# Relative bias of the near keys: rows stored 128 times in DRAM and read with a shorter pitch, in place of mirroring products

## The edit

The row of each head is stored 128 times in DRAM (8 x 128 x 384 numbers), and partition p is read at 127 + 383 p within each head's block, which is copy p of the row at offset 127 - p. So `bias8` arrives in the right order and the flipped identity, the four products and the four copies out of PSUM go. In SyncE's queue the store moves from ahead of the first modulation weights (`ada1`) to behind the chunk `("ri", 0)`, and the read moves behind `("ri", 1)` and two more chunks of modulation weights (`ada2`). TensorE waits for neither any more; VectorE waits for the read where it waited for the copies.

```diff
@@ -119,7 +119,7 @@
     wide = [at(O_X + 4096 + 1024 * i, SEQ) for i in range(2)]
     pT = [at(O_X + 6144 + 1024 * i, NT, P) for i in range(2)]
     vT = wide[1]
-    flip, upto = at(O_X + 7168, P), at(O_X + 7168 + P, P)
+    upto = at(O_X + 7168, P)
     chosen = [at(O_X + 4096 + HALF * i, HALF).bitcast(BF16) for i in range(2)]
     lbr = at(O_X + 6144, 2, RW)
     lb, one_lb = lbr[:, 0, :], lbr[:, 1, :]
...
@@ -183,7 +183,7 @@
     pp = [ctx.enter_context(nc.psum_tensor(f"pp{i}", [P, 1024], F32)) for i in range(4)]
     bank = [pp[i // 2][:, (i % 2) * HALF:(i % 2 + 1) * HALF] for i in range(8)]
 
-    bias_d = nc.dram_tensor("bias_rows", [NH, 384], F32, kind="Internal").ap()
+    bias_d = nc.dram_tensor("bias_rows", [NH, P, 384], F32, kind="Internal").ap()
     x_d = T["x"].rearrange("(t p) d -> t p d", p=P)
     w_in, w_ada = T["w_in"], T["w_ada"]
 
...
@@ -477,8 +475,6 @@
         sp.dma_start(rb_sb[:, :], T["rel_bias"]).then_inc(const_loaded, 16)
         sp.dma_start(bk_sb, T["bucket_steps"]).then_inc(const_loaded, 16)
         load_x(range(3, NT))
-        sp.wait_ge(brow_ready, 1)
-        sp.dma_start(bias_d, brow).then_inc(stored, 16)
         load(*[("ada1", k) for k in range(5)])
         sp.dma_start(valid[:, :], T["tile_valid"]).then_inc(valid_loaded, 16)
         load(("ada1", 5), ("first", 0), ("ada1", 6), ("ada1", 7), ("first", 1), "kv", "uq")
...
@@ -490,9 +486,12 @@
         for part in range(2):
             sp.dma_start(late_rows[part][0:97:32, :], T["b_ada"][:, (2 + 2 * part) * D:(4 + 2 * part) * D].rearrange("o (s c) -> (o s) c", s=4)).then_inc(row_bias_loaded, 16)
         load(("ada2", 0), ("ri", 0))
+        sp.wait_ge(brow_ready, 1)
+        sp.dma_start(bias_d, brow.unsqueeze(1).broadcast_to([NH, P, 384])).then_inc(stored, 16)
+        load(("ri", 1), *[("ada2", 2 * k) for k in range(1, 3)])
         sp.wait_ge(stored, 16)
-        sp.dma_start(bias8[:, :, :], bass.AP(bias_d.tensor, 0, [[1, P], [384, NH], [1, 256]])).then_inc(bias_loaded, 16)
-        load(("ri", 1), *[("ada2", 2 * k) for k in range(1, KD)])
+        sp.dma_start(bias8[:, :, :], bass.AP(bias_d.tensor, P - 1, [[383, P], [384 * P, NH], [1, 256]])).then_inc(bias_loaded, 16)
+        load(*[("ada2", 2 * k) for k in range(3, KD)])
         load(*[name for name, _, _ in late])
         sp.wait_ge(ring_used, used(("gate", KD - 1)))
         load(*[("ada2", 2 * k + 1) for k in range(6)])
...
@@ -549,8 +548,6 @@
             pool.tensor_tensor(kT_lo, k_raw, kT_hi.bitcast(F32), ALU.subtract).then_inc(k_lo_ready, 1)
 
         keys_rest()
-        link(pool.memset(flip, 0.0))
-        pool.affine_select(out=flip, in_=flip, compare_op=ALU.not_equal, fill=1.0, base=1 - P, pattern=[[1, P]], channel_multiplier=1).then_inc(consts_ready, 1)
         pool.affine_select(out=upto, in_=ones[:, :], compare_op=ALU.is_ge, fill=0.0, base=0, pattern=[[1, P]], channel_multiplier=-1).then_inc(consts_ready, 1)
 
         pool.wait_ge(lb_ready, 1)
...
@@ -745,9 +742,6 @@
         act.activation(rq_tok, bank[6], ACT.Silu).then_inc(silu_done, 1)
         act.wait_ge(ring_used, used(("rg", 1)))
         act.activation(rg_tok, bank[5], ACT.Silu).then_inc(silu_done, 1)
-        for j in range(4):
-            act.wait_ge(bias_full, j + 1)
-            act.activation(bias8[:, 2 * j:2 * j + 2, :], bank[j].rearrange("p (h j) -> p h j", h=2), ACT.Copy).then_inc(bias_ready, 1)
         for e in LATE[8:12]:
             split_hi(act, e)
         act.wait_ge(cum_ready, 1)
...
@@ -1077,17 +1071,12 @@
                 pe.wait_ge(ri_read, 4)
                 turn4(bank[7], [sg[:, OWN, h * P:(h + 1) * P] for h in range(RH)]).then_inc(rec_turned, 1)
         pe.wait_ge(ri_read, NT)
-        pe.wait_ge(consts_ready, 5)
-        pe.wait_ge(bias_loaded, 16)
+        pe.wait_ge(consts_ready, 4)
         pe.wait_ge(rows_added, 1)
-        for j in range(4):
-            pe.matmul(bank[j], flip, bias8[:, 2 * j:2 * j + 2, :], start=True, stop=True).then_inc(bias_full, 1)
         pe.wait_ge(silu_done, 1)
         turn4(bank[6], [rq_tok[:, h * P:(h + 1) * P] for h in range(RH)]).then_inc(rec_turned, 1)
 
         def gate_chunk(k):
-            if k == 0:
-                pe.wait_ge(bias_ready, 4)
             for x, e in enumerate(chunks[("gate", k)]["pieces"]):
                 hi, lo = use(e, 2, HALF)
                 for y in range(2):
...
@@ -1531,7 +1520,7 @@
         dve.wait_ge(chosen_ready, 1)
         forbid()
         place(7)
-        dve.wait_ge(bias_ready, 4)
+        dve.wait_ge(bias_loaded, 16)
         dve.tensor_tensor(bias8[:, :, :], bias8[:, :, :], score[:, SEQ - 256:SEQ].unsqueeze(1).broadcast_to([P, NH, 256]), ALU.add).then_inc(near_ready, 1)
 
         def recurrence_out(part):
```

More of the change, by code:

```diff
@@ L223, in emit @@
     root_ready = sem("root_ready")
-    bias_ready = sem("bias_ready")
     h_hi_ready = sem("h_hi_ready")
@@ L262, in emit @@
     ring_used = sem("ring_used")
-    bias_full = sem("bias_full")
     cqt_full = sem("cqt_full")
```

## The computation

```python
def dsa_attention(q, k, v, qi, ki, wi, rel_bias):
    ...
        dist = pos_q[None, :, None] - idx
        valid = dist >= 0
        bias = rel_bias[t5_bucket(jnp.maximum(dist, 0))].astype(jnp.float32)
        ...
        s = jnp.einsum('bqgrd,bqkgd->bqgrk', qg, ksel).astype(jnp.float32) * attn_scale + bias
...
    g_attn, g_rec = jnp.split(jax.nn.sigmoid(gates), 2, axis=-1)
    mixed = (g_attn * y_attn + g_rec * y_rec) @ w_out[layer]
    x = x + g1 * mixed
    ffn = (jax.nn.silu(h2 @ w_ffn_gate[layer]) * (h2 @ w_ffn_up[layer])) @ w_ffn_down[layer]
```

## Baseline

| what | value |
|---|---|
| time, median of 3 | 477.42 us (477.38 to 479.17) |
| the profiled execution's own time | 475.67 us |
| span of its slowest core | 474.0 us |
| TensorE (PE) busy | 408.2 us, 86% |
| VectorE (DVE) busy | 334.7 us, 71% |
| ScalarE (ACT) busy | 252.8 us, 53% |
| GpSimd (POOL) busy | 88.3 us, 19% |
| DMA | 96.99 MB, mean 205 GB/s |
| the chain that ended last | PE 65%, DVE 11%, DMA 11%, ACT 7%, issue 4% |

### Profiler output for the unedited kernel

The page is one execution under the profiler, slowest core; times in us unless marked ns, Lnnn a source line. Parts: engine busy times, 40 slices in busy tenths (PEclk is TensorE's granted clock), DMA queues, the critical chain, the costliest instruction groups (busy, mean ns, idle before and its releaser), DMA issues.

```text
span 474.0 us, 5679 instructions; the slowest of 8 cores (465.4 to 474.0 us)
## 1 busy us (share of the span) xinstructions
PE 408.2 (86%) x2163; PEld 310.4 (65%) x2163; DVE 334.7 (71%) x498; ACT 252.8 (53%) x349; POOL 88.3 (19%) x75
## 2 busy tenths in 40 slices
PE   0176599999999999998899897887997999998983
PEld 0053288678877766776577786656676888886762
DVE  0275265997799998346699946664785977988884
ACT  1754164486721302139776537553653867776772
POOL 1000130000156580239296300000000000000000
PEclk9989579999999999999999999998996999999999
DMA  8988933902012732578460099980865599999951
GB/s 200 318 287 242 290 138 91 333 22 89 1 51 80 301 108 84 145 247 285 166 208 17 0 308 323 338 319 0 307 236 214 188 313 322 335 334 341 324 237 44
DMA packets 23553, 96.99 MB, mean 205 GB/s; under 512 B 1899, under 2 KB 5086, under 8 KB 17382
## 3 DMA queue, kind: packets, MB, share of 16 engines
q1 hardware_dynamic: 23526, 96.63, 61.2%
HBM read 96.09 MB, written 0.54 MB: 204 GB/s over the span
## 4 chain that ended last, share of the span: by engine, by line
PE 65%; DVE 11%; DMA 11%; ACT 7%; issue 4%; POOL 1%; SPq 1%; DVEq 0%; ACTq 0%
PE pp L883 17%; PE pp L885 16%; PE pp L884 16%; DMA region<-in_w_ffn_down 5%; DVE rounded L454 4%; DMA region<-in_w_ada 3%; PE pp L1177 2%; DMA region<-in_b_ada 2%; ACT rounded L446 2%; PE pp L1035 2%; PE pp L878 2%; PE pp L1133 1%; PE pp L911 1%; PE pp L1117 1%; DMA region<-in_w_out 1%
## 5 line engine op out<-in xcount | busy, mean ns | idle before, releaser
L883 PE MATMUL pp<-rounded,rounded 128*128 128x512 f32 (+2 forms) x404 | 163.6, 405 | 11.1 <-DVE rounded L454 3.0
L884 PE MATMUL pp<-rounded,rounded 128*128 128x512 f32 (+2 forms) x404 | 156.9, 388 | 0.0
L885 PE MATMUL pp<-rounded,rounded 128*128 128x512 f32 (+2 forms) x404 | 156.7, 388 | 0.0
L454 DVE TENSOR_TENSOR rounded<-region,rounded 128x1024 fp32r<-128x1024 f32 (+1 forms) x110 | 129.9, 1228 | 29.3 <-ACT rounded L446 29.0
L446 ACT ACTIVATE rounded<-region 128x1024 fp32r<-128x1024 f32 (+1 forms) x118 | 115.6, 1023 | 55.1 <-PE pp L885 19.1
L883 PEld LDWEIGHTS pp<-rounded,rounded 128*128 128x128 f32 x404 | 77.4, 192 | 41.6 <-issue 17.4
L885 PEld LDWEIGHTS pp<-rounded,rounded 128*128 128x128 f32 x404 | 77.4, 192 | 15.8
L884 PEld LDWEIGHTS pp<-rounded,rounded 128*128 128x128 f32 x404 | 77.6, 192 | 15.1 <-issue 1.4
L1462 DVE TENSOR_SCALAR_CACHE_REDUCE region<-region,ss 128x1024 bf16<-128x1024 f32 x32 | 40.9, 1279 | 1.1
L878 PE MATMUL pp<-ident,region 128*128 128x128 f32 x114 | 17.8, 307 | 12.7 <-DVE region L1336 9.9
L454 POOL TENSOR_TENSOR rounded<-region,rounded 128x1024 fp32r<-128x1024 f32 x8 | 19.8, 2489 | 40.6 <-ACT rounded L446 40.6
(11 more groups left out here) (239 smaller groups left out, 506.4 us busy)
## 6 DMA issues: line engine op xcount, KB each, us to landing
region<-in_w_ada SPq DMA_DIRECT2D x24, 1024.0 KB, 9.3
region<-in_w_in SPq DMA_DIRECT2D x17, 1024.0 KB, 5.9
region<-in_w_gate_up SPq DMA_DIRECT2D x16, 1024.0 KB, 7.0
region<-in_w_ffn_down SPq DMA_DIRECT2D x11, 1024.0 KB, 12.6
region<-in_w_gate_up SPq DMA_DIRECT2D x8, 768.0 KB, 9.0
region<-in_x SPq DMA_DIRECT2D x9, 512.0 KB, 8.9
region<-in_w_out SPq DMA_DIRECT2D x4, 1024.0 KB, 14.0
region<-in_w_branch_rec SPq DMA_DIRECT2D x2, 1024.0 KB, 15.4
```

The lines of the kernel that those rows point to most:

```text
L454: engine.tensor_tensor(p["lo"], p["raw"], p["hi"].bitcast(F32), ALU.subtract).then_inc(lo_dve if name == "dve" else lo_pool, 1)
L883: pe.matmul(out, ah, bh, start=start, stop=False)
L884: pe.matmul(out, ah, bl, start=False, stop=False)
L885: return pe.matmul(out, al, bh, start=False, stop=stop)
```

## On the chip

The kernel now needs 0.69% less time.

The changed kernel takes 474.25 us (473.82 to 475.8, 7 executions) where the kernel before takes 477.52 us (477.25 to 479.17): a ratio of 0.9931, with a 95% interval of 0.9912 to 0.995. Measured a second time, on another chip, it is 475.67 against 478.17 us, 0.9951 (0.9929 to 0.9972). Medians are of all executions, ratios and mean spans of the fast ones alone (those in which neither die ran longer at a lower clock); one later group of runs fell on a chip where most cores were granted only 0.90 to 0.93 of the clock, and there the text compares dies, or pairs of cores, that all kept at least 0.944.

A forecast was written before the change was run, and what follows sets the result against it. The prediction took TensorE to bound the kernel where the mirroring products stand. 477.4 us less 2.2 us is 475.2 us; with perhaps a little more from the earlier ScalarE, it forecast 475.1 us, between 473.6 and 477.0.

The forecast's parts named there:

- a term priced at nothing: Added traffic, a 1.57 MB store and the bias-row read around 150 us: no cost, DMA engines being busy for 0.44.
- Gate products 2.2 us sooner: After the silu, without mirroring products and copies: gate products start near 228.7 us in place of 230.88, 2.2 us less.
- All of it reaching the end: From the gate products to the kernel's end: loads behind are released by TensorE's progress, so the whole 2.2 us arrives.
- No gain from the head of the queue: Store moved from ahead of the first modulation weights: no gain, since those are in before TensorE asks for them.
- The strongest way to a slower kernel: Around 150 us, the 1 KB-row read delays modulation weights, TensorE waits some 5 us: about 480.2 us; slower by over 0.5%: 0.09.

## Afterwards

### Why the prediction named the right time by a sum that did not hold

The prediction was 475.1 us, between 473.6 and 477.0: 2.2 us less because the gate products behind the mirroring products start sooner, all of it reaching the end, and nothing for the added traffic or the new order of the queue. The time came to 474.25 us, 0.9931 (0.9912 to 0.995) of the kernel before, and on a second chip to 475.67 us, 0.9951 (0.9929 to 0.9972). The time lies in the range; two terms of the sum do not hold.

That the number came out is luck: of the 2.2 us that the products were to give, 0.2 to 1.1 us came through, and a term priced at nothing gave another 1.9 us.

**The main cause is the wide form of the store and the read in DRAM, not the missing products.** On one chip, the changed kernel took 0.9951 of the kernel before, and with the 12 KB store and the mirrored read put back, and nothing else undone, 0.9995 (0.998 to 1.0009). That is 477.54 against 475.67 us, 1.9 us, and 1.7 us in the mean span of all cores, which hang on the 1.57 MB store and the read from its copies. That the traffic could be priced at nothing, since the DMA engines were busy for 0.44 of the stretch from 140 to 160 us, was the step that failed, and it failed in the good direction. Around the read it held, with TensorE busy for 20.00 of the 20 us from 150 to 170; what it missed shows much later. In the profiled executions the difference lies between the end of the attention and the end of the kernel, 200 us and more behind the store: 142.9 us with the narrow store (29.36 + 113.56, a mean over the cores) and 141.2 us with the wide one (28.45 + 112.76). Of these 1.7 us, 0.9 go with the clock, which fell once more on 4 of 8 cores with the narrow store and on 1 with the wide one in these two executions. Over all executions that are compared the granted clock is nearly the same, 0.9566 and 0.9571, which by our estimate (0.0005 of 472 us) is worth 0.2 us, so the clock does not make the 1.7 us of the mean span. The rest is where weights are streamed: from 385 to 405 us the wide form moved 337 GB/s and the narrow one 320, and three late cores of the narrow form waited for a load there, no core of the wide one.

**How the wide form does it is not settled.** The kernel before with the larger tensor allocated, but only its first copies used, took 0.9998 (0.9937 to 1.0059), and runs with the narrow form and without the products also used the bias rows mirrored, so the tensor's size and the values of the bias are rivals. Both were tried only on a chip whose clock was low. Among the pairs of cores there that were granted at least 0.944, the larger tensor alone gave no gain (469.8 against 469.4 us of mean span, standard error 0.2 each), and the wide form with mirrored rows took 468.1 us (0.4), 1.3 us less than the kernel before. That speaks for the traffic and against both rivals. The store and the read were not tried apart, and why a transfer that is over by 165 us makes loads behind 385 us faster is open.

**Gate products 2.2 us sooner: right.** Without the four mirroring products and their copies the first gate product was to start 2.2 us earlier. From the silu ahead of it it is 4.20 us where it was 6.38, with VectorE's memset, copy and subtraction as the limit, as the sum had it.

**All of it reaching the end: wrong.** The loads behind this point follow TensorE's progress, so the 2.2 us were to arrive whole at the end of the kernel. TensorE stood idle for 2.84 us ahead of the gate products, where it had been 1.69, and its granted clock fell from 1.00 to 0.63 in the 4 us from 228 us on, that is, for part of them, from the level of 2.4 GHz to that of 1.2 GHz. Products of 0.23 us took 0.43 us, and 1.1 us of the 2.2 were left at the next use of the bias (46.30 in place of 47.41 us). Four products of the old size put into the gap, with no reader, kept the clock at 1.00 and brought that stretch to 45.06 us: 1.24 us is the price of the fall. The end of the kernel gets it back: the mean span was 468.7 us, and 470.5 us on the same chip for the changed kernel with the gap empty (and a wait put back at the head of its queue). The Trainium skill, "TensorE: Matmul & The Clock Gate", in "What's actually happening", says that the throttled state is the default and that activity releases it; the trace agrees, with 0.63 behind the gap and 1.00 where it was filled. The rest went when the clock fell a second time, at the end of the attention: 13.41 us from the last softmax reduction where it was 12.15, with 16 small products of one core at 3.62 in place of 2.07 us. Why it falls there more often without the mirroring products is open; with the gap filled it still fell on 7 of 8 cores. Leaving out the products and copies alone gave 0.9977 (0.9953 to 1.0001) of the kernel before, and together with the queue's new order 0.9995 (0.998 to 1.0009): between 1.1 and 0.2 us of the 2.2 came through.

**No gain from the head of the queue: the outcome is right, its reason is not.** The store and its wait moved away from the head of the queue, and this was priced at nothing because the first modulation weights are in before TensorE asks for them. They are not. TensorE's waits up to 90 us on core 0 of the kernel before, in total, times, longest:

```profile
PE pp L911 <- DMA region<-in_w_ada: 6.5, 2, 5.6
```

On the eight cores it waited 5.2 to 8.0 us for them before and 5.4 to 7.9 us after the change: the wait is there, and moving the store does not shorten it. The new order alone took 1.0003 (0.9976 to 1.003), and the wait for the rows put back ahead of the first modulation weights left the changed kernel at 0.9952 (0.9924 to 0.9979).

**The strongest way to a slower kernel was a real one.** It was that the read holds up the modulation weights behind it for some 5 us. In the changed kernel TensorE is busy for 20.00 of the 20 us from 150 to 170, around its read. But with the large tensor and only its first copies read, the read took 18.6 us to land in place of 10.5, and TensorE waited 4.2 us for the modulation weights. Rows packed in 12 KB landed in 11.2 us at the same place. So the slow read goes with eight rows 192 KiB apart that all partitions read; separate copies and packed rows were both quicker.

### What to carry to other kernels

Before a transfer is called early enough, read the wait of the engine that uses it: here TensorE waited 5 us and more for weights that were taken to be in. Work that fills a wait of TensorE may pay for itself by keeping the clock up: look at the granted clock behind the gap before counting the time saved, and price the products that follow at both levels. When parts of a change do not add up to the whole, run the whole and the parts on one chip, and look at the mean over all cores beside the slowest one. A gain that stays within the range of a forecast can still come from a term that was priced at nothing.

### What the hardware showed that was not expected

The store of 8 rows 128 times left the DMA engines half busy for a long time. The window from 92 to 118 us on core 0, changed kernel, and then the same with the narrow store (columns as above):

```profile
92.00:118.00 26.00, 25.05 (x122) 19.55 (x121) 22.53 (x19) 19.61 (x21) 0.00 (x0) 1.00 0.52 75
```

```profile
92.00:118.00 26.00, 25.63 (x122) 20.67 (x121) 20.98 (x19) 19.97 (x21) 0.00 (x0) 1.00 0.12 41
```

Within it the changed kernel moved a steady 51 GB/s at a share of 0.45 (96 to 108 us), with TensorE nearly always busy. The Trainium skill, "DMA: Bandwidth & Descriptors", in "Why a DMA increments its semaphore by 16 and not by 1", says that the number of engines that take part is the largest one up to 16 that divides the slowest dimension of both access patterns. For the eight rows of this store that would be eight engines; the share of 0.45, just under a half, agrees with that, though the trace does not show which engines took part.

Whether the clock falls behind a wait is not a matter of the wait alone. At the end of the attention the same wait of 2.99 us for the same softmax was there before and after: before, 5 of 8 cores kept 1.00 behind it and needed 11.6 us for that stretch, 3 did not and needed 13.0 or 13.1; after, all eight needed 12.8 to 14.4. Over all profiles, the clock fell there on 10 of 24 cores in the kernels with the mirroring products and on 63 of 64 in those without, the one with the filled gap among them.
